# Eight token blocks taken in three parts: mixing, queries, picks and expert gathers of the parts interleaved

## The chip, the cores and the metric

The program runs on one core of a Trainium2 chip. The metric is the device time of one execution in microseconds. TensorE multiplies matrices, VectorE (DVE) and ScalarE (ACT) work on elements, GpSimd (POOL) here mainly issues gathers, SyncE (SP) issues loads and stores.

## The reference

One layer over 1024 tokens of width 1024, all in float32. In short:

```python
h  = layer_norm(x)
hw = h @ w_in                       # [pool 512 | q 512 | k 512 | v 512]
a  = pool_mixer(hw[pool])           # trailing means over 2/4/8/16 tokens minus the token, one 128x128 map a group
b  = stick_breaking(q, k, v)        # 8 heads x 64, strictly causal:
                                    #   z = q.k/8; A = exp(log_sigmoid(z) + sum over later keys of log_sigmoid(-z)); A @ v
x1 = layer_norm(alpha * h + concat(a, b) @ w_out)
# PEER: 8 heads; per head two key halves of 128 keys
s  = (x1 @ w_query) . sub_keys      # top 16 of 128 for each half -> sums of pairs -> top 16 -> expert index, softmax gate
u  = u_table[idx]; hid = x1 . u     # 128 picks a token out of 16384 experts
y  = sum_k gelu(hid_k) * gate_k * v_table[idx_k]
out = layer_norm(alpha * x1 + y)
```

## The kernel before

The tokens form eight blocks of 128. The stages follow one another. First come norm, transposes and the whole input projection (L726) with V (L751) and the pooling. Then comes the attention: query block b meets key blocks b, b-1, ..., 0. Such a meeting is a pair; there are 36, and each is done in two halves of four heads (c = 0, 1), a half step each. In a half step TensorE makes scores (L772), ScalarE makes |z|, exp, log (L565, L567, L569) into a tile `soft`, VectorE makes the softplus (L1024) from it into `sp`, GpSimd adds `sp` into a running sum (L456), TensorE adds both into the score bank (L779, L782), ScalarE takes the exponential (L575), and TensorE multiplies by V (L790). The output projection of block b-1 (L805, w_out resident in SBUF) and its norm (`norm_1`) stand at the start of block b.

Then the queries of all blocks are made (L846), scored (L868), and VectorE picks head by head for all eight blocks (`top16`, L1059 to L1070; candidate sums L1096 to L1105; the table of equalities L1117, which GpSimd multiplies and folds, L469 to L477; the reduction L1076).

After that the blocks are treated in two ways. Blocks 0 to 3 (`GATHERED`) fetch the rows of their picks with indirect DMAs: for every pick of every token one U row and one V row, so one gather fetches 128 rows of 4 KB for one pick number of a block. A unit is one block and one head, 16 picks. VectorE makes a dot product from each U row (`dot`, L1175) and adds each V row into the result (`add_row`, L1183). Blocks 4 to 7 (`DENSE`, 512 tokens) go over all 16384 experts in 128 tiles of 128 experts. For them a table of gates is built first: from one-hot rows (L1141, L1144) TensorE makes the gate matrix of a token (L889), in 64 batches of eight tokens, kept in DRAM (`gates_scratch`). In the dense stage TensorE makes a hidden tile (`hidden_tile`, L903, eight products of 512 columns), ScalarE the gelu (L681), VectorE the product with the gate tile (L1192). Every four tiles TensorE makes eight output banks (`output_bank`, L914), and VectorE adds each into the result in SBUF (L1198).

Unit n of the gathers and group n of four tiles are tied together: there are 32 of each, and VectorE's program holds both in one written order. The order on every engine is the order of the code; semaphores tie the engines. U rows have a ring of four slots, V rows one of eight; GpSimd issues U and V gathers by turns (L494, L499), each after its slot is free. The attention is written out, the dense stage is a hardware loop.

## Time and profile before

| | |
|---|---|
| median of three runs | 3146.14 us (3145.18 to 3147.97) |
| the profiled execution: its own time, its span | 3150.58 us, 3149.0 us |
| granted TensorE clock, mean | 0.965 |
| TensorE (PE) busy | 2781.0 us, 88% of the span |
| VectorE (DVE) busy | 2211.9 us, 70% |
| ScalarE (ACT) busy | 444.8 us, 14% |
| GpSimd (POOL) busy | 1429.4 us, 45% |
| DMA | 788.89 MB, 251 GB/s over the span |

The strips of the page show the stages, 79 us to a digit (busy tenths; the clock in tenths; DMA share; GB/s):

```profile
PE   5999999899776066389999999999999999999995
DVE  4202322317999699558888888888798887888888
PEclk9999999999998599889999999999999999999998
DMA  4111000001000034899999999999999999999995
GB/s 179 47 47 60 34 21 14 16 19 34 27 21 1 0 93 128 260 374 407 408 408 402 405 400 391 408 406 400 367 405 403 409 408 379 407 405 393 405 410 221
```

Projection and attention fill the first eight digits, queries and picks the next five, the gate tables up to the seventeenth, and the dense tiles with the gathers the rest. A busy matmul row is pipelined, so PE busy is an upper figure.

### The profile page before, as it was taken

To read this page: it belongs to the slowest core of one execution; us is meant where nothing else is said; L and a number is where in the kernel's file an instruction comes from. 1 tells how busy PE (TensorE), PEld (TensorE's weight loads), DVE (VectorE), ACT (ScalarE), POOL (GpSimd) and SP (SyncE) were. 2 spreads that over 40 slices of the span, in tenths; PEclk is the share of its full clock that TensorE was granted. 3 is DMA by queue.
4 is the path that set the end of the run, shared out by engine and by line. 5 is a ranking of instruction groups with operands and counts; after the bars stand their busy time and mean duration, and the time that the engine had idled before them with its cause. 6 is when DMAs were issued, how large, how long until landed. Compare 5 with 4: busy or idle time off the path is not lost.

```text
span 3149.0 us, 29435 instructions
## 1 busy us (share of the span) xinstructions
PE 2781.0 (88%) x8252; PEld 1352.2 (43%) x8252; DVE 2211.9 (70%) x4695; ACT 444.8 (14%) x751; POOL 1429.4 (45%) x1149
## 2 busy tenths in 40 slices
PE   5999999899776066389999999999999999999995
PEld 3444444444433055334444444444444444444442
DVE  4202322317999699558888888888798887888888
ACT  1112454540000033300000010000010000000000
POOL 1000121212444500057666656666667665666663
PEclk9999999999998599889999999999999999999998
DMA  4111000001000034899999999999999999999995
GB/s 179 47 47 60 34 21 14 16 19 34 27 21 1 0 93 128 260 374 407 408 408 402 405 400 391 408 406 400 367 405 403 409 408 379 407 405 393 405 410 221
DMA packets 281831, 788.89 MB, mean 251 GB/s; under 512 B 22673, under 2 KB 88977, under 8 KB 281745
## 3 DMA queue, kind: packets, MB, share of 16 engines
q0 software_dynamic: 148608, 541.13, 43.6%
q1 hardware_dynamic: 93568, 141.56, 12.8%
q10 hardware_dynamic: 39568, 105.27, 8.6%
q8 instruction: 26, 0.43, 0.1%
q14 instruction: 61, 0.49, 0.0%
HBM read 741.74 MB, written 46.14 MB: 250 GB/s over the span
## 4 chain that ended last, share of the span: by engine, by line
PE 56%; issue 14%; DVE 11%; DMA 8%; POOL 7%; ACT 3%; DVEq 0%; POOLq 0%; ACTq 0%; SPq 0%
PE bank L914 21%; PE bank L903 20%; DMA arena<-in_peer_u,idx_u 7%; PE bank L726 5%; DVE arena L1144 4%; POOL arena L469 3%; PE bank L805 3%; PE bank L772 3%; DVE arena L1141 2%; PE bank L751 2%; POOL arena L473 2%; DVE arena L1183 1%; DVE arena L1175 1%; ACT arena L575 1%; ACT arena L567 1%
## 5 line engine op out<-in xcount | busy, mean ns | idle before, releaser
L903 PE MATMUL bank<-arena 128*128 128x512 f32 x2048 | 902.3, 594 | 39.5 <-DMA arena<-in_u_tiles 39.5
L914 PE MATMUL bank<-arena 128*128 128x512 f32 x2048 | 901.0, 593 | 9.7 <-DVE arena L1192 9.7
L494 POOL DMA_INDIRECT arena<-in_peer_u,idx_u x512 | 594.6, 1161 | 688.4 <-DVE arena L1175 319.3
L1175 DVE SCALAR_TENSOR_TENSOR arena<-arena 128x1024 f32<-128x1024 f32 x512 | 624.1, 1223 | 236.9 <-DMA arena<-in_peer_u,idx_u 211.1
L1183 DVE SCALAR_TENSOR_TENSOR arena<-arena,act_g 128x1024 f32 (+1 forms) x512 | 658.6, 1286 | 8.9 <-DVE act_g L1167 8.0
L499 POOL DMA_INDIRECT arena<-in_peer_v,idx_v x512 | 570.0, 1113 | 164.9 <-issue 161.6
L903 PEld LDWEIGHTS bank<-arena 128*128 128x128 f32 x2048 | 389.7, 190 | 531.4 <-issue 489.5
L914 PEld LDWEIGHTS bank<-arena 128*128 128x128 f32 x2048 | 389.6, 190 | 501.1 <-issue 487.1
L681 ACT ACTIVATE arena<-bank 128x512 f32<-128x512 f32 x128 | 76.4, 597 | 1476.1 <-PE bank L903 1475.7
L846 PE MATMUL bank<-arena 128*128 128x512 f32 x512 | 223.8, 595 | 1.1 <-ACT arena L584 1.1
L1198 DVE TENSOR_TENSOR arena<-arena,bank 128x512 f32<-128x512 f32 x256 | 167.2, 677 | 70.2 <-PE bank L914 69.9
L469 POOL TENSOR_TENSOR arena<-arena 128x6400 f32<-128x6400 f32 x8 | 100.5, 12565 | 242.6 <-DVE arena L1117 242.6
L889 PE MATMUL bank<-arena 128*128 128x128 f32 x1024 | 132.4, 283 | 74.4 <-ACT arena L642 50.1
L456 POOL TENSOR_TENSOR arena<-arena 128x512 f32<-128x512 f32 x56 | 75.4, 1346 | 269.7 <-PE bank L779 151.2
L726 PE MATMUL bank<-arena 128*128 128x512 f32 x384 | 166.4, 595 | 0.0
L1024 DVE SCALAR_TENSOR_TENSOR arena<-bank,arena 128x512 f32<-128x512 f32 x72 | 49.7, 691 | 159.8 <-ACT arena L569 159.8
L889 PEld LDWEIGHTS bank<-arena 128*128 128x128 f32 x1024 | 120.7, 194 | 86.4 <-ACT arena L642 58.1
L846 PEld LDWEIGHTS bank<-arena 128*128 128x128 f32 x512 | 97.2, 193 | 116.7 <-issue 115.4
L1144 DVE TENSOR_SCALAR arena<-iota_k,arena 128x128 f32<-128x128 f32 x512 | 136.0, 329 | 0.0
L448 POOL MEMSET arena<- 128x512 f32 x16 | 7.9, 526 | 254.9 <-DVE arena L1003 211.8
L1003 DVE TENSOR_SCALAR arena<-bank,pool_bs 128x1024 f32<-128x1024 f32 x4 | 5.4, 1344 | 160.8 <-PE bank L758 160.8
L772 PE MATMUL bank<-arena 128*128 128x128 f32 x576 | 86.3, 299 | 31.9 <-ACT arena L575 16.9
(128 smaller groups left out, 2017.1 us busy)
## 6 DMA issues: line engine op xcount, KB each, us to landing
arena<-in_u_tiles ACTq DMA_DIRECT2D x128, 512.0 KB, 6.8
arena<-in_peer_v SPq DMA_DIRECT2D x32, 2048.0 KB, 15.9
gates_scratch<-arena SPq DMA_DIRECT2D x8, 4096.0 KB, 22.9
arena<-gates_scratch ACTq DMA_DIRECT2D x128, 256.0 KB, 8.3
arena<-in_wq_chunks SPq DMA_DIRECT2D x16, 512.0 KB, 3.3
arena<-in_peer_u,idx_u POOLq DMA_INDIRECT x512, 8.9
arena<-in_peer_v,idx_v POOLq DMA_INDIRECT x512, 9.1
arena<-in_x SPq DMA_DIRECT2D x8, 512.0 KB, 4.1
```

The lines of the kernel that those rows point to most:

```text
L469: pool.tensor_tensor(match4, match4, cand_e[par].unsqueeze(2).broadcast_to([P, BLOCKS, TOPK, CANDS]), ALU.mult).then_inc(match_folded, 1)
L494: pool.indirect_dma_start(u_ring[:, k % U_RING, :], None, peer_u, bass.IndirectOffsetOnAxis(ap=idx_u[:, u_par, k:k + 1], axis=0)).then_inc ...
L499: pool.indirect_dma_start(v_ring[:, k % V_RING, :], None, peer_v, bass.IndirectOffsetOnAxis(ap=idx_v[:, v_par, k:k + 1], axis=0)).then_inc ...
L726: mm = pe.matmul(bank[:, 4 * half + s, :], w_ring[:, s, c, :], hT[:, c, cols(half, HALF)], start=(c == 0), stop=(c == DCH - 1))
L772: mm = pe.matmul(z[:, c, cols(hh)], uqk[:, 8 + h // 2, cols(key)], q_pad[:, h, :], start=(hh == 0), stop=True, skip_group_check=True)
L846: mm = pe.matmul(bank[:, 2 * (s % 2) + half, :], w_ring[:, s, c, :], hT[:, c, cols(half, HALF)], start=(c == 0), stop=(c == DCH - 1))
L889: mm = pe.matmul(bank[:, 2 * slot + t // 4, cols(t % 4)], key2_hot[:, slot, t // 4, t % 4, :], key1_hot[:, slot, t // 4, t % 4, :], start= ...
L903: mm = pe.matmul(bank[:, q % 2, :], ut_ring[:, q % 2, c, :], hT[:, c, DT:SEQ], start=(c == 0), stop=(c == DCH - 1))
L914: mm = pe.matmul(bank[:, 2 + o % OUT_RING, :], act_ring[:, s, cols(o // 2)], vt_ring[:, s, cols(o % 2, HALF)], start=(q == 0), stop=(q == ...
L1144: m = dve.tensor_scalar(key1_hot[:, slot, k // 4, k % 4, :], iota_k[:], pick_rows[:, 0, t * BATCH + k:t * BATCH + k + 1], pick_rows[:, 2, ...
L1175: dve.scalar_tensor_tensor(row, row, 1.0, of_block(x1_all, b), ALU.mult, ALU.mult, accum_out=hid[:, par, k:k + 1]).then_inc(u_free, 1)
L1183: dve.scalar_tensor_tensor(of_block(res, b), v_ring[:, s, :], act_g[:, par, k:k + 1], of_block(res, b), ALU.mult, ALU.add).then_inc(v_free, 1)
```

## The change

The program is written anew in three parts, `PARTS = ((0, 1), (2, 3, 4), (5, 6, 7))`.

- Only the first half of the projection is made ahead; chunks of the second half (tokens 512 to 1023) are placed in the attention of blocks 0 and 1 and behind the queries of part 0.
- Order of TensorE: attention of blocks 0 and 1; queries of part 0; rest of the projection; attention 2 to 5; queries of part 1; attention 6 and 7; then the gate batches, three after each query chunk of part 2.
- VectorE interleaves by a `Filler`: a generator of small pieces, each with an estimated length, out of which `fill(us)` takes pieces until the estimate is used. `early` (picks of part 0 and the 128 dots of block 0) is filled into the attention of blocks 2 to 5, `middle` (picks of part 1) into blocks 6 and 7, `late` into the gate batches (1.4 each) and the dense tiles (12.0 each): the 128 dots of block 1, the picks of part 2 with the 128 V rows of block 1, then the 24 units of blocks 5 to 7.
- Block 0 gets its V rows otherwise. The activations and picks are transposed, so that a gather fetches the 128 picked rows of one token, and TensorE sums them (`lane_products`): four tokens make a lane step of eight products 32 wide with their activations on a diagonal, over 512 columns. 32 such steps stand in the attention of blocks 6 and 7, one a half step, the rest behind it.
- The running sum of the attention moves from GpSimd to VectorE (`add_sum`), and the softplus works in the tile that ScalarE wrote, so `soft` and `sp` are one tile.
- The multiplication in the picks moves from GpSimd to VectorE (L542).
- w_in, w_out and w_query come in chunks of 512 KB through one ring of three slots (`W_ORDER`, 136 chunks), w_out anew for each of the eight blocks.
- Dense are three blocks (2, 3, 4; 384 tokens). Their six output banks stay in PSUM over all 128 tiles, so that the additions L1198 go and one addition at the end remains. Gathered are five blocks. The gate table has 48 batches with two slots for one-hot rows instead of four.
- The V ring has six slots instead of eight. No loop is left; all is written out.

The core of the diff:

```diff
+PARTS = ((0, 1), (2, 3, 4), (5, 6, 7))
+DENSE_FIRST = 2
+DENSE = 3
-HOT_RING = 4
+HOT_RING = 2
-V_RING = 8
+W_RING = 3
+V_RING = 6
...
+    def fill(self, us):
+        self.left += us
+        while self.left > 0 and not self.done:
+            try:
+                self.left -= next(self.pieces)
...
+            def attention(b, between):
+                mask_diagonal(b)
+                softplus(b, 0, 0)
+                softplus(b, 0, 1)
+                between(1.0)
+                if b not in (0, 2):
+                    norm_1(b - 1)
+                for i in range(1, b + 1):
+                    for c in range(HALVES):
+                        add_sum(b, i - 1, c)
+                        between(0.5)
+                        softplus(b, i, c)
+                        between(0.5)
...
+            early = Filler(early_picks())
+            early.fill(70.0)
+            pool_mix(1)
+            early.fill(50.0)
+            for b in (2, 3, 4, 5):
+                attention(b, lambda share: early.fill(2.6 * share))
+            early.finish()
+            act_0()
+            middle = Filler(middle_picks())
+            middle.fill(70.0)
+            for b in (6, 7):
+                attention(b, lambda share: middle.fill(4.0 * share))
+            norm_1(BLOCKS - 1)
+            middle.finish()
...
+            for j in range(TILES):
...
+                dve.tensor_tensor(act_ring[:, j % ACT_RING, :].rearrange("p (b t) -> p b t", b=STAGES),
...
+                late.fill(12.0)
...
+            def gather_lane(v, t):
+                need(pool, lanes_done, (v - V_RING) // LANES + 1)
...
+            def lane_products():
+                for s in range(P // LANES):
+                    pe.wait_ge(diag_made, s // QUARTER + 1)
+                    for half in range(2):
+                        for j in range(LANES):
+                            v = LANES * s + j
+                            if half == 0:
+                                pe.wait_ge(v_loaded[v % V_RING], 16 * (v // V_RING + 1))
+                            mm = pe.matmul(bank[cols(j, 32), V_BANK + half, :], diag[s // QUARTER % 2][:, s % QUARTER, j, :],
...
+            def output_tile(j):
+                pe.wait_ge(vt_loaded[j % VT_RING], 16 * (j // VT_RING + 1))
+                pe.wait_ge(act_made, j + 1)
+                for o in range(OUTS):
+                    mm = pe.matmul(bank[:, 2 + o, :], act_ring[:, j % ACT_RING, cols(o // 2)], vt_ring[:, j % VT_RING, cols(o % 2, HALF)],
+                                   start=(j == 0), stop=(j == TILES - 1), skip_group_check=True)
```

TensorE in the attention. In the kernel before, inside a block (L772 scores, L779 and L782 sums, L790 product with V):

```order
L790 MATMUL bank<-arena 64x128 x4
L772 MATMUL bank<-arena 128x128 x4
L779 MATMUL bank<-arena,neg_tri 128x512
L782 MATMUL bank<-arena,neg_ones 128x512
L790 MATMUL bank<-arena 64x128 x4
L772 MATMUL bank<-arena 128x128 x4
L779 MATMUL bank<-arena,neg_tri 128x512
L782 MATMUL bank<-arena,neg_ones 128x512
```

In the changed kernel, in block 6 (L1215 scores, L1223 and L1226 sums, L1319 a lane step, L1237 product with V):

```order
L1319 MATMUL bank<-arena 32x512 x8
L1237 MATMUL bank<-arena 64x128 x4
L1215 MATMUL bank<-arena 128x256 x2
L1223 MATMUL bank<-arena,neg_tri 128x512
L1226 MATMUL bank<-arena,neg_ones 128x512
L1319 MATMUL bank<-arena 32x512 x8
L1237 MATMUL bank<-arena 64x128 x4
L1215 MATMUL bank<-arena 128x256 x2
L1223 MATMUL bank<-arena,neg_tri 128x512
L1226 MATMUL bank<-arena,neg_ones 128x512
```

A lane step stands between the sums and the product with V of each half step, so what it waits for holds up the next scores too.

VectorE in the attention. In the kernel before, the end of a norm, ten half steps, and the mask of the next block:

```order
L955 SCALAR_TENSOR_TENSOR arena<-arena,rstd 128x1024
L1024 SCALAR_TENSOR_TENSOR arena<-bank,arena 128x512 x10
L1016 TENSOR_TENSOR bank<-bank,cap 128x512 x2
L1024 SCALAR_TENSOR_TENSOR arena<-bank,arena 128x512 x2
L1029 SCALAR_TENSOR_TENSOR arena<-arena,bank 128x1024
```

In the changed kernel, in block 5 (L448 softplus, L465 the running sum, L563 a dot of block 0):

```order
L448 SCALAR_TENSOR_TENSOR arena<-bank,arena 128x512
L465 TENSOR_TENSOR arena<-arena 128x512
L563 SCALAR_TENSOR_TENSOR arena,hid<-arena 128x1024
L448 SCALAR_TENSOR_TENSOR arena<-bank,arena 128x512
L563 SCALAR_TENSOR_TENSOR arena,hid<-arena 128x1024
L465 TENSOR_TENSOR arena<-arena 128x512
L563 SCALAR_TENSOR_TENSOR arena,hid<-arena 128x1024
L448 SCALAR_TENSOR_TENSOR arena<-bank,arena 128x512
L563 SCALAR_TENSOR_TENSOR arena,hid<-arena 128x1024
L465 TENSOR_TENSOR arena<-arena 128x512
```

The sum has come to VectorE, and pieces of the filler stand between sum and softplus and behind the softplus.

VectorE in the dense stage. In the kernel before, within a unit (L1175 dot, L1183 row, L1192 product with the gate tile, L1198 addition of an output bank; ISA and REGISTER_ALU are register work):

```order
L1192 TENSOR_TENSOR arena<-arena 128x512
L1196 REGISTER_ALU
L1198 TENSOR_TENSOR arena<-arena,bank 128x512
L1196 REGISTER_ALU
L1198 TENSOR_TENSOR arena<-arena,bank 128x512
L1173 ISA
L1175 SCALAR_TENSOR_TENSOR arena,hid<-arena 128x1024
L1182 REGISTER_ALU
L1183 SCALAR_TENSOR_TENSOR arena<-arena,act_g 128x1024
L1175 SCALAR_TENSOR_TENSOR arena,hid<-arena 128x1024
L1182 REGISTER_ALU
L1183 SCALAR_TENSOR_TENSOR arena<-arena,act_g 128x1024
```

In the changed kernel, one tile of the units of blocks 5 to 7 (L735 product with the gate tile, L563 dot, L630 row):

```order
L735 TENSOR_TENSOR arena<-arena 128x384
L563 SCALAR_TENSOR_TENSOR arena,hid<-arena 128x1024
L630 SCALAR_TENSOR_TENSOR arena<-arena,act_g 128x1024
L563 SCALAR_TENSOR_TENSOR arena,hid<-arena 128x1024
L630 SCALAR_TENSOR_TENSOR arena<-arena,act_g 128x1024
L563 SCALAR_TENSOR_TENSOR arena,hid<-arena 128x1024
L630 SCALAR_TENSOR_TENSOR arena<-arena,act_g 128x1024
L563 SCALAR_TENSOR_TENSOR arena,hid<-arena 128x1024
L630 SCALAR_TENSOR_TENSOR arena<-arena,act_g 128x1024
L563 SCALAR_TENSOR_TENSOR arena,hid<-arena 128x1024
```

Between two tiles VectorE has nine dots and rows instead of eight, and no additions of output banks.

## Rows read from the trace of the kernel before

**Rows 1.** Windows by stage: time and instructions of each engine, clock, DMA share, GB/s.

```profile
300.00:660.00 360.00, 327.57 (x1534) 177.10 (x1533) 96.18 (x145) 176.03 (x293) 76.25 (x64) 0.98 0.06 21
1082.00:1308.00 226.00, 135.23 (x1036) 123.09 (x1036) 209.00 (x586) 71.45 (x132) 8.74 (x2) 0.95 0.44 130
1308.00:1345.00 37.00, 0.41 (x1) 0.41 (x2) 0.17 (x1) 8.64 (x9) 3.87 (x4) 0.51 0.94 270
1600.00:1900.00 300.00, 300.00 (x700) 132.82 (x700) 252.01 (x352) 19.46 (x33) 189.47 (x171) 1.00 1.02 401
```

**Rows 2.** Windows of 5 us within the dense stage, same columns.

```profile
1905.00:1910.00 5.00, 5.00 (x13) 2.24 (x12) 4.40 (x7) 0.00 (x0) 3.78 (x5) 1.00 1.03 411
1955.00:1960.00 5.00, 5.00 (x13) 2.19 (x12) 4.74 (x7) 0.60 (x1) 3.84 (x4) 1.00 1.03 410
```

**Rows 3.** Chain of work that ended last: start, duration, what.

```profile
68.19 144.22 PE bank L726 x336
...
419.29 14.75 PE bank L805 x32
474.92 13.74 PE bank L805 x32
```

**Rows 4.** Timeline of ScalarE in block 6: start, duration, instruction.

```profile
567.24 0.60 ACT L565 ACTIVATE arena<-bank 128x512 f32<-128x512 f32 x1 [1.25 <-PE bank L772]
...
568.53 0.72 ACT L569 ACTIVATE arena<-arena,one_col 128x512 f32<-128x512 f32 x1
```

**Rows 5.** Timeline of VectorE in block 6, softplus of two half steps.

```profile
565.54 0.69 DVE L1024 SCALAR_TENSOR_TENSOR arena<-bank,arena 128x512 f32<-128x512 f32 x1 [4.31 <-ACT arena L569]
569.29 0.69 DVE L1024 SCALAR_TENSOR_TENSOR arena<-bank,arena 128x512 f32<-128x512 f32 x1 [3.05 <-ACT arena L569]
```

**Rows 6.** Timeline of VectorE: norm of block 7, then a head's picks.

```profile
695.77 1.22 DVE L1029 SCALAR_TENSOR_TENSOR arena<-arena,bank 128x1024 f32<-128x1024 f32 x1 [18.74 <-PE bank L805]
...
701.13 1.28 DVE L955 SCALAR_TENSOR_TENSOR arena<-arena,rstd 128x1024 f32<-128x1024 f32 x1 [0.16 <-DVE rstd L954]
715.13 1.68 DVE L1059 MAX8 arena<-bank 128x8 f32<-128x128 f32 x8 [12.71 <-PE bank L868]
...
725.57 0.23 DVE L1094 CAST arena<-arena 128x128 f32<-128x128 uint32 x1
...
742.48 0.23 DVE L1094 CAST arena<-arena 128x128 f32<-128x128 uint32 x1
...
745.14 0.21 DVE L1059 MAX8 arena<-arena 128x8 f32<-128x50 f32 x1
```

**Rows 7.** Groups by line and shape: busy, mean ns, idle before.

```profile
L1192 DVE TENSOR_TENSOR arena<-arena 128x512 f32<-128x512 f32 x128 | 89.3, 698 | 0.0
L772 PE MATMUL bank<-arena 128*128 128x128 f32 x576 | 86.3, 299 | 31.9 <-ACT arena L575 16.9 <-ACT arena L555 11.1 <-issue 1.9
...
L1117 DVE TENSOR_TENSOR arena<-iota_k,arena 128x6400 f32<-128x6400 f32 x8 | 54.5, 6818 | 0.0
...
L790 PE MATMUL bank<-arena 128*64 128x128 f32 x576 | 45.9, 286 | 0.0
...
L1076 DVE TENSOR_REDUCE arena<-arena 128x128 f32<-128x1664 f32 x8 | 15.1, 1886 | 22.9 <-POOL arena L477 21.9
```

**Rows 8.** U gathers (L494), whole run: issue to landing.

```profile
DMA to landing us min/median/max: 4.4/8.9/17.8
```

**Rows 9.** V gathers (L499), window 3085 to 3120: issue to landing.

```profile
DMA to landing us min/median/max: 5.6/6.1/6.5
```

**Rows 10.** Timeline of VectorE in the dense stage: dot, row, gate product.

```profile
1848.20 1.23 DVE L1175 SCALAR_TENSOR_TENSOR arena<-arena 128x1024 f32<-128x1024 f32 x1
...
1849.35 1.28 DVE L1183 SCALAR_TENSOR_TENSOR arena<-arena,act_g 128x1024 f32 x1
1850.55 0.72 DVE L1192 TENSOR_TENSOR arena<-arena 128x512 f32<-128x512 f32 x1
```

**Rows 11.** Timeline of VectorE at the end: the first statistics of the tail.

```profile
3120.01 0.69 DVE L939 BATCH_NORM_STATS2 stats<-arena 128x6 f32<-128x512 f32 x1
```

More of the change, by code:

```diff
@@ new lines, in _ @@
+            for b in (2, 3, 4, 5):
+                attention(b)
+            queries(1)
+            pe.wait_ge(act0_ready, 1)
+            pe.transpose(bank[:, Q_BANK[0], 0:P], hid0[:], ident[:])
+            pe.transpose(bank[:, Q_BANK[1], 0:P], idx0_f[:], ident[:]).then_inc(act0_turned, 1)
+            pe.wait_ge(pool_mixed, 2 * GROUPS)
+            lanes = Filler(lane_products())
+            for b in (6, 7):
+                attention(b, beside=lambda: lanes.fill(1.8))
+            output_projection(BLOCKS - 1)
```

1830 lines of the change are left out of this document (977 added, 853 removed).

## The prediction

> **What bounds the kernel now.** I read the stages first, by engine [rows 1]. In the attention (300 to 660 us) TensorE is busy 327.57 of 360 us. While gate tables are built (1082 to 1308) VectorE is busy 209.00 of 226 us, 3.53 us for each of 64 batches. From 1345 on the dense tiles and the gathers run together: TensorE is busy 300.00 of 300 us, and the DMA share is 1.02 at 401 GB/s. So two resources are full there at once. The fine windows [rows 2] say what kind of full: 411 and 410 GB/s at a share of 1.03, and the thirty other windows between 1905 and 2065 stand at 398 to 411. A flat line while demand goes up and down is a cap. I take 406 GB/s for a long stretch. TensorE's need fits it by chance: a tile there costs 32 instructions of 0.429 us (144.22 us for 336, [rows 3]), 13.73 us, and moves eight gathers of 0.524 MB, two weight tiles of 0.524 MB and 0.262 MB of gates, 5.5 MB, which is 401 GB/s.
>
> So the question is what each stage of the new kernel costs on VectorE, on TensorE and in bytes. Prices: a float32 product is two instructions, 0.858 us at 512 columns, in proportion for fewer. A dot is 1.15 us (1848.20 to 1849.35) and a row addition 1.20 (1849.35 to 1850.55) [rows 10]. A norm with its residual is 6.6 us (695.77 to 701.13 and 1.28) [rows 6]. One half of a key search over 8 blocks is 10.4 us (715.13 to 725.57), 1.3 a block; candidate lists are at most 2.7 us (742.48 to 745.14), taken as 2.0 for two or three blocks [rows 6]. The equality table is 6.82 us for 6400 elements and a reduction 1.89 for 1664 [rows 7]; the multiplication is priced like the equality, and the search among 50 candidates lies between nothing and the 128-wide one's 1.3 a block, taken as 0.8. With 0.5 us a search for links a head of two blocks comes to 16.4 us and one of three to 22.7.
>
> **The change stage by stage**, as a time line from the span's start.
>
> To 161. The first half of the projection: the fourth chunk starts at 68.19 [rows 3] and ends at 75; eight chunks of 6.87 are 55, four V products 27.5, pool 3.4.
>
> To 278. Blocks 0 and 1: eight late chunks 55, three pairs at 7.5 (two half steps of 3.75, [rows 5]) 22, two output projections 31, drains 9. A projection was 16 products, 13.75; its weights now come in eight chunks through a ring of three, which a load of 4.4 us and 1.72 of use would pace at 16.3. I take 15.5.
>
> To 446. Queries of part 0: 16 x (3.43 + 0.43) = 62, to 340. The rest of the projection, 58, to 398. VectorE meanwhile picks, then waits for x1 rows that come only behind the last query chunk. Then it stands in `early.fill(50.0)` (17 dots, about 22 us of picks) with attention block 2 behind it: 47, uncovered by TensorE. A dot with only U gathers in flight is paced by the ring of four: landing 4.4 us [rows 8] to 6.1 [rows 9], plus dot and handshake 1.4, over four, is 1.45 to 1.9; taken 1.5.
>
> To 684. Blocks 2 to 5. Before, a block was 55.63 us from projection to projection (419.29 to 474.92, i = 4, [rows 3]): 13.75, four pairs of 7.5, 11.9 of head and drain. Now VectorE does the sum and the softplus, and ScalarE's three activations (567.24 to 569.25, 2.0 us, [rows 4]) wait for the sum, as they write into the same tile. A half step on VectorE is sum 0.65, wait 2.15, softplus 0.65, filler about 1.2: 4.7, a pair 9.4. A block is 15.5 + 6.6 (norm, now ahead of the sum) + 9.4 per pair + 8.3: 59, 68, 77 for blocks 3 to 5, and 34 for block 2, which has no projection. Bounds of a pair: 7.5 and 12.
>
> To 812. `early.finish()` has 61 dots and two heads left: 92 + 33 = 124, longer than the 92 of the queries of part 1 beside it. 4 for the turn of the activations.
>
> To 872. `middle.fill(70.0)`: 2.6 heads, 60, with block 6 behind it. TensorE has one projection as cover.
>
> To 1135. Blocks 6 and 7 carry one lane step a half step. A step needs four V rows in a ring of six: two of them can be issued only when the step before is done. The second issue is 1.3 us later, landing 4.4 to 6.1, product 1.7: 7.6 to 9.2; taken 8.3, against 3.75 before and 5.7 for VectorE with fillers. 13 pairs x 16.6 = 216, heads and drains 47.
> The price of a lane step on TensorE is not in the trace. Eight 512-column products in a row would be 6.9 us; the nearest row is the value product, where two 64-wide column groups alternate: 576 instructions busy 45.9 us against 86.3 for 576 full-width ones of the same columns (L790, L772, [rows 7]). Halves nearly double; I take quarters as fourfold, 1.7. At 6.9 a half step would be 10.3, and the stage with its end +65.
> The Trainium skill says (TensorEngine Tiling (Array Packing), Theoretical Speedup) up to 4x for a dimension of at most 32, which is the 1.7; but also (Tiling Modes, Key Properties) that a change of mode drains TensorE, and each step changes it twice. The trace agrees with the first as far as 64 wide.
>
> To 1200. Output projection 15.5, five lane steps left 42, then splitting and turning the picks 8.
>
> To 1433. 48 gate batches: 3.53 becomes 3.4 + 1.15 for a dot, 4.6; 221. 12 for the last store and the first gate load; before this gap was 37 [rows 1].
>
> The dense stage, 128 tiles. TensorE needs 8 x 0.644 + 6 x 0.858 = 10.3 us a tile: 1316 against 1758 before, and the additions of outputs (256 on VectorE) go. But gathers are 640 U and 640 V instead of 512 and 512. Outside the stage lie 128 U, 128 V and 50 dots; 974 stay, nearly as many as before. The numbers in the code (12.0 estimated us of VectorE a tile) deal them out unevenly. (a) Tiles 0 to 8: 78 dots, U only. Ring of four under tile traffic, landing about 6.5: 2.0 a dot, 156. (b) To tile 41: eight heads 182, 128 rows at 1.22 156, gate products (0.7 x 3/4) 16: 354, VectorE; DMA needs only 270 of it. (c) Tiles 41 to 127: 756 gathers and 87 tiles of 1.245 MB (the gates are 0.197 now) are 504.7 MB, at 406 GB/s 1243 us, 14.3 a tile; VectorE needs 11, TensorE 10.3. Both wait for DMA. Norms among it 10, last rows 15. Sum 1778, to 3211.
> The Trainium skill (DMA: Bandwidth & Descriptors, Where 436 GB/s comes from) puts the port ceiling at 435, an estimate of 1160 for (c), and the HBM share of one core at about 358, an estimate of 1410. The trace lies between and decides.
>
> End: before, five norms took 29 us (3120.01 to 3149, [rows 11]); four and three residuals 28. Sum 3239 against a span of 3149.0. Its own time lay 1.6 above the span and 4.4 above the median, so 3236; forecast 3240, 3.0% slower. The dense stage is 1778 against 1775 (from 1345 to 3120), so the gain of 3/8 of the output work is not paid out; the front is 1433 against 1345.
>
> **Rivals.**
> A, faster. The attention hides its fillers: the waits of VectorE and of the lane steps run beside each other and pairs stay near 7.5. For it: VectorE is busy 96 of 360 us there [rows 1]. Against it: the sum now stands ahead of the activations on the same tile, and a lane's landing has nothing to shorten it. All of it is 14 x 1.9 + 13 x 9.1 = 145 less: 3095. It decides where the 54 half steps average under 4.7 instead of 6.4. 13%.
> B, slower yet. Phase (c) is paced by the rings, not by bytes: with four U slots a pair is (landing + 2.7) / 4, 2.9 us at the median landing 8.9, 3.6 at 11.7; maximum 17.8 [rows 8]. At 3.6 the 384 pairs take 1382: 3380. 13%.
> C, tiles at VectorE's 11 us because DMA gives more than 410: 128 x 11 + 15 = 1423: 2885. It needs over 500 GB/s; rows 2 speak against it. The page's 435 would give 3157. 3%.
> D, lane steps not concurrent: 3305. 9%.
>
> **Numbers.** Forecast 62%, A 13, B 13, C 3, D 9. Own spread of the forecast: lanes 40 each way, pairs 30, phase (a) 40, (c) 50: about 90, 3150 to 3330. With A and B mostly in: 3120 to 3390. What the measurement tells from no change is 0.2%, 6 us. Faster: A, C and 1 in the forecast's tail, 17%; same 4%; slower 79%.
>
> **What would show it.** Stages by windows: dense stage near 1780 with DMA share 1.0 and TensorE busy about 70% in its last 1250 us, and a DMA share near 0.75 in the part with picks. VectorE's waits there on gathers, not on TensorE. Half steps of 4.7 in blocks 2 to 5 and 8.3 in 6 and 7, TensorE waiting there for the V gathers. TensorE idle about 50 us before block 2 and before block 6. If phase (c) stays under 12 us a tile, or the front ends before 1330, the forecast is wrong.

## The result and the profile after

The changed kernel takes 3356.61 us (median of 4 runs, 3350.85 to 3361.27); the kernel before, on the same chip, 3145.66 (3144.55 to 3147.97). The ratio is 1.0662, 95% interval 1.0649 to 1.0675. The direction was forecast, but the size was not: the forecast was 94 us slower and it came out 211 us slower. The time lies above the forecast's own spread (3150 to 3330) and only within the wider 3120 to 3390 that takes in rivals A and B. So 117 us are to be explained.

The page of the changed kernel: span, busy time of the engines, strips (84 us to a digit), DMA:

```profile
span 3353.1 us, 25070 instructions
PE 2570.7 (77%) x7931; PEld 1316.5 (39%) x7931; DVE 2323.8 (69%) x4966; ACT 420.6 (13%) x779; POOL 1513.6 (45%) x1312
PE   6999657792588868876788988777878778787773
DVE  5024666577845369956788887777877777776779
PEclk9999879996799979988899998898889988888986
DMA  5144554377366757798768569999999999999997
GB/s 205 51 144 163 190 175 131 121 281 245 119 232 227 247 193 277 286 333 308 289 234 313 226 256 358 406 398 400 394 404 403 402 405 392 404 363 395 404 406 269
DMA packets 306674, 959.44 MB, mean 286 GB/s; under 512 B 28656, under 2 KB 83696, under 8 KB 305008
```

Beside the strips of before: the DMA is now used from the third digit on, as the change has it, but never full ahead of the dense stage, and in the 19th to 24th digit (the first third of the dense stage) its share lies at 5 to 8 tenths and its rate falls to 226 GB/s. Before, once full it stayed full. TensorE is busy 210 us less (2781.0 before) and nowhere full for long. The mean granted clock fell from 0.965 to 0.899.

The same by stage (columns as in [rows 1]):

```profile
446.00:684.00 238.00, 185.11 (x708) 95.59 (x708) 137.53 (x327) 95.71 (x159) 43.70 (x41) 0.93 0.46 153
684.00:872.00 188.00, 104.91 (x359) 62.92 (x358) 145.35 (x488) 19.48 (x38) 69.92 (x60) 0.78 0.66 229
872.00:1150.00 278.00, 218.69 (x928) 80.60 (x928) 141.59 (x522) 78.43 (x130) 106.22 (x109) 0.93 0.64 213
1150.00:1231.00 81.00, 51.90 (x145) 13.82 (x145) 36.53 (x118) 3.37 (x8) 26.42 (x22) 0.78 0.68 230
1231.00:1461.00 230.00, 194.35 (x1139) 152.56 (x1140) 211.15 (x532) 70.65 (x132) 82.54 (x50) 0.97 0.76 272
1461.00:1632.00 171.00, 111.14 (x266) 53.88 (x264) 99.75 (x164) 3.92 (x8) 85.80 (x78) 0.86 0.91 325
1632.00:2041.00 409.00, 356.93 (x914) 179.80 (x915) 345.61 (x932) 23.18 (x42) 153.96 (x129) 0.94 0.69 267
2400.00:2800.00 400.00, 318.44 (x773) 156.44 (x772) 310.25 (x406) 16.70 (x39) 280.51 (x242) 0.90 1.03 402
```

They are: attention blocks 2 to 5; dots and queries of part 1; attention blocks 6 and 7; the end of block 7; gate batches; the dense stage with the 78 dots of block 1 (a), with picks and rows of block 1 (b), and a piece of the rest (c). VectorE's first product with a gate tile (L735) starts at 1461.42, the 42nd at 2039.15, the last at 3299.59. Against my time line:

| stretch | forecast | measured | more |
|---|---|---|---|
| front, to VectorE's first gate product | 1433 | 1461 | 28 |
| (a) 78 dots, U gathers alone | 156 | 171 | 15 |
| (b) eight heads of picks, 128 rows | 354 | 409 | 55 |
| (c) the rest, to the tail | 1268 | 1286 | 18 |

Together 116; the tail is 26 against 28. In (c) the rate is 402 GB/s from 2400 to 2800 and 395 over the whole of 2041 to 3300, where 406 stood in the sum. TensorE is busy 80% of (c), not the 70% of the forecast; it runs at a granted clock of 0.90 there.

What (b) looks like, in windows within one head's cycle of 51 us (picks, then 16 rows in a burst):

```profile
1744.00:1756.00 12.00, 12.00 (x33) 6.12 (x32) 11.69 (x38) 0.49 (x1) 0.00 (x0) 0.99 0.00 1
1762.00:1792.00 30.00, 22.53 (x60) 11.26 (x59) 22.22 (x49) 1.47 (x3) 17.04 (x14) 0.94 1.03 409
```

While VectorE picks, all slots of all rings are filled and nothing moves: 1 GB/s. In the burst everything is asked for at once, at 409 GB/s and a share of 1.03, the cap of [rows 2], while VectorE works 22 of 30 us. My sum had compared the two resources over the whole stretch (354 of VectorE, 270 of DMA) and taken the larger. That holds only if the smaller one can work ahead, and six V slots are 7 us of work for VectorE, no more.

The waits of the whole run (engine, line, releaser: us, times, longest) name the other stretches:

```profile
POOL arena L861 <- DVE arena L563: 783.1, 276, 58.9
DVE arena L563 <- DMA arena<-in_peer_u,arena: 411.0, 288, 5.6
PE bank L1390 <- DVE arena L735: 289.5, 74, 14.3
POOL arena L876 <- PE bank L1319: 226.9, 31, 61.2
```

VectorE waits 411 us for U rows; GpSimd waits 783 for a free U slot. The last row is the lane steps: GpSimd waits for TensorE to free V slots. In blocks 6 and 7 one half step reads so, on GpSimd and TensorE (timelines):

```profile
938.28 0.94 POOL L876 DMA_INDIRECT arena<-in_peer_v,arena  x1 [4.03 <-PE bank L1319]
939.53 0.94 POOL L876 DMA_INDIRECT arena<-in_peer_v,arena  x1 [0.30 <-issue]
...
938.53 1.13 PE L1215 MATMUL bank<-arena 128*128 128x256 f32 x4
939.50 1.02 PE L1223 MATMUL bank<-arena,neg_tri 128*128 128x512 f32 x2
...
941.31 2.19 PE L1319 MATMUL bank<-arena 128*32 128x512 f32 x6
944.90 1.90 PE L1319 MATMUL bank<-arena 128*32 128x512 f32 x10 [1.41 <-DMA arena<-in_peer_v,arena]
946.74 0.66 PE L1237 MATMUL bank<-arena 128*64 128x128 f32 x8
```

The step of 936.11 ends at 938; only then the last two of the next four rows are asked for, the second at 939.53; TensorE takes up the rest of its step at 944.90 and needs 1.90 for ten instructions. A half step is 8.69 (softplus at 933.12 and 941.81), close to the 8.3 of the prediction and by its mechanism.

### The profile page after: what moved, and what is told of

Its sections match the earlier page's. It is cut to its first block, busy times and chain, and to the rows that moved or that the text cites. A ratio compares the mean times of both kernels' runs of the same rounds, so it can differ in the third digit from the quotient of the medians.

```text
span 3353.1 us, 25070 instructions
## 1 busy us (share of the span) xinstructions
PE 2570.7 (77%) x7931; PEld 1316.5 (39%) x7931; DVE 2323.8 (69%) x4966; ACT 420.6 (13%) x779; POOL 1513.6 (45%) x1312
## 3 DMA queue, kind: packets, MB, share of 16 engines
q8 instruction: 63, 1.03, 0.1%
## 4 chain that ended last, share of the span: by engine, by line
DMA 35%; DVE 21%; PE 17%; POOL 16%; issue 9%; ACT 2%; DVEq 0%; SPq 0%; ACTq 0%; POOLq 0%
DMA arena<-in_peer_u,arena 24%; DMA arena<-in_peer_v,arena 8%; POOL arena L861 8%; POOL arena L898 7%; PE bank L1167 5%; DVE arena L563 4%; PE bank L1297 3%; PE bank L1319 2%; PE bank L1251 2%; DVE arena L724 2%; DMA arena<-in_w_out 2%; PE bank L1180 2%; DVE arena L670 1%; DVE arena L539 1%; PE bank L1371 1%
## 5 line engine op out<-in xcount | busy, mean ns | idle before, releaser
L861 POOL DMA_INDIRECT arena<-in_peer_u,arena x640 | 790.6, 1235 | 1125.9 <-DVE arena L563 783.1
L563 DVE SCALAR_TENSOR_TENSOR arena<-arena 128x1024 f32<-128x1024 f32 x640 | 781.0, 1224 | 449.3 <-DMA arena<-in_peer_u,arena 411.0
L1390 PE MATMUL bank<-arena 128*128 128x512 f32 x1536 | 778.7, 662 | 289.8 <-DVE arena L735 289.5
L1382 PE MATMUL bank<-arena 128*128 128x384 f32 x2048 | 715.9, 505 | 103.8 <-DMA arena<-in_u_tiles 52.9
L898 POOL DMA_INDIRECT arena<-in_peer_v,arena x512 | 578.9, 1131 | 367.6 <-DVE arena L670 222.2
L630 DVE SCALAR_TENSOR_TENSOR arena<-arena,act_g 128x1024 f32<-128x1024 f32 x384 | 493.2, 1284 | 5.5 <-DMA arena<-in_peer_v,arena 0.8
L876 POOL DMA_INDIRECT arena<-in_peer_v,arena x128 | 133.5, 1043 | 256.1 <-PE bank L1319 226.9
L1297 PE MATMUL bank<-arena 128*128 128x384 f32 (+1 forms) x768 | 230.5, 454 | 1.8 <-issue 1.2
L670 DVE SCALAR_TENSOR_TENSOR arena<-arena 128x1024 f32<-128x1024 f32 x128 | 164.4, 1284 | 57.6 <-DMA arena<-in_peer_v,arena 49.7
L1319 PE MATMUL bank<-arena 128*32 128x512 f32 x512 | 134.0, 688 | 56.5 <-DMA arena<-in_peer_v,arena 56.1
L1167 PE MATMUL bank<-arena 128*128 128x512 f32 x384 | 168.5, 597 | 0.5 <-issue 0.5
L448 DVE SCALAR_TENSOR_TENSOR arena<-bank,arena 128x512 f32<-128x512 f32 x72 | 49.8, 691 | 151.6 <-ACT arena L983 151.4
L1223 PE MATMUL bank<-arena,neg_tri 128*128 128x512 f32 x144 | 82.8, 659 | 93.4 <-DVE arena L448 93.4
L1251 PE MATMUL bank<-arena 128*128 128x512 f32 x256 | 122.9, 626 | 21.0 <-DMA arena<-in_w_out 20.0
L1215 PE MATMUL bank<-arena 128*128 128x256 f32 x288 | 90.2, 446 | 53.4 <-ACT arena L989 42.5
L1371 PE MATMUL bank<-arena 128*128 128x128 f32 x768 | 92.4, 277 | 27.3 <-issue 27.3
```

The source lines that it names most:

```text
L563: dve.scalar_tensor_tensor(row, row, 1.0, x1_row(b), ALU.mult, ALU.mult, accum_out=into).then_inc(u_free, 1)
L630: dve.scalar_tensor_tensor(res[b], v_ring[:, v % V_RING, :], act_g[:, u % 2, k:k + 1], res[b], ALU.mult, ALU.add).then_inc(v_free, 1)
L670: dve.scalar_tensor_tensor(res[1], v_ring[:, v % V_RING, :], hid1[:, k:k + 1], res[1], ALU.mult, ALU.add).then_inc(v_free, 1)
L861: pool.indirect_dma_start(u_ring[:, d % U_RING, :], None, peer_u, bass.IndirectOffsetOnAxis(ap=idx_all[:, b * PICKS + col:b * PICKS + col ...
L876: pool.indirect_dma_start(v_ring[:, v % V_RING, :], None, peer_v, bass.IndirectOffsetOnAxis(ap=idx0_t[:, t:t + 1], axis=0)).then_inc(v_loa ...
L898: pool.indirect_dma_start(v_ring[:, v % V_RING, :], None, peer_v, bass.IndirectOffsetOnAxis(ap=idx_all[:, n:n + 1], axis=0)).then_inc(v_lo ...
```

## Experiments

Theory T: the dense stage lost its time where gathers stand still beside picks, and everywhere else two of four limits take turns: bytes (402 GB/s), the latency of a ring divided by its slots, VectorE's sum, GpSimd's queue. Rivals are given with each run. Times are medians; "less" is against 3357 unless said otherwise. The kernel before, run beside each, lay at 3145.66 to 3149.13, so a difference of 3 us says nothing. In this section tiles are counted by VectorE's gate products (L735 and its like).

**Rows of block 1 between the pieces of the picks.**

```
-  for k in range((h - 1) * TOPK, h * TOPK): row_1(k); yield 1.35
-  if h < PEER_HEADS: yield from pick_head(2, h)
+  for cost in pick_head(2, h):
+      yield cost
+      # 2 or 3 of the 128 rows after each of the 49 pieces
```

> Changed from the changed kernel: the 128 row additions of block 1 no longer stand in bursts of 16 behind each head's picks, but between the seven pieces of the picks of seven heads. Theory T (the picks part, tiles 8 to 41, took 409 us instead of 354 because the rings are full while VectorE picks, so the DMA stands still there and is saturated in the burst behind): the part falls to about 355 and the kernel by about 50, to 3300; the landing of the V rows there falls from 8 us to about 6, and no window of 12 us shows a DMA share of 0. Rival R (VectorE's own work and its semaphores set the part, my prices for the picks were too low): the part stays at 409 within 8, the kernel within 10 of 3357.

3305.43 us, 51 less. The same 12 us window as above, and the whole part:

```profile
1744.00:1756.00 12.00, 10.84 (x30) 5.24 (x29) 11.65 (x30) 0.49 (x1) 6.81 (x5) 1.00 0.94 313
1640.00:1990.00 350.00, 337.08 (x906) 171.57 (x905) 336.53 (x896) 20.57 (x37) 184.94 (x124) 1.00 0.84 301
```

The DMA works during picks (0.94), and tiles 9 to 41 take 350 us instead of 403, with VectorE busy 337 of 350. So 354 was the right price for VectorE's work, and the order of that work cost 53. The V rows land after 6.7 us at the median there instead of 8.6. This is the largest missing term, shown.

**Eight U slots from dot 192 on, four V tile slots instead of eight.** `u_ring` gets four slots of the V tile ring's memory; the slot and the round of a dot are counted anew from dot 192.

> Changed: from the third set of dots on the U gathers go through eight slots instead of four; the ring of V tiles shrinks from eight to four for it. Theory T (the last 87 tiles are paced by bytes, 402 GB/s): they stay at 14.8 us a tile within 2%, the landings of the gathers grow from 10 to about 17 us, the kernel stays within 20 of 3357. Rival R (my rival B in a small size: the ring of four and its latency pace them): they fall to 12.5 us a tile or less, the kernel to about 3150 to 3200. A shorter V tile ring could cost a few tens of us in either case.

3321.34 us, 35 less, more than the 20 that theory T allowed. Tiles 0 to 9 take 139 us instead of 175, tiles 9 to 41 take 383 instead of 403, and tiles 41 to 127 14.83 us each instead of 14.66, with U landings of 14.3 at the median instead of 10.2. More slots help where U gathers run alone (a), and do nothing where bytes are full (c): the rows just land later. The 20 us in (b), where no dot runs, are put down to the shorter V tile ring, the edit's only other part: VectorE waits 27.5 us for V rows there instead of 48.8, as fewer weight tiles are fetched in the burst. That reason is argued, not shown. Rival B's mechanism (four slots pace (c)) falls.

**Half V rows in blocks 5 to 7.** Left out: half the bytes of each of these 384 gathers. Each fetches 2 KB pieces of the table seen as half rows.

```
-  pool.indirect_dma_start(v_ring[:, v % V_RING, :], None, peer_v, ...)
+  wide = v < V_UNITS
+  pool.indirect_dma_start(v_ring[:, v % V_RING, 0:D if wide else HALF], None,
+                          peer_v if wide else peer_v.rearrange("e (r d) -> (e r) d", r=2), ...)
```

> Changed: the V gathers of the three gathered blocks fetch only half rows (the values are then not the reference's); VectorE adds whole rows as before. In the last 87 tiles this takes 384 x 0.26 = 101 MB out of 505. Theory T (bytes): at 402 GB/s these tiles need 1005 us instead of 1256, 11.6 us each, and VectorE's 11 is nearly the bound then: the kernel falls by 220 to 250, to about 3110 to 3140. Rival R (ring latency or VectorE already paces): under 60 us gained, the DMA share falls to 0.8.

3299.82 us (one run), 57 less: a tile of (c) takes 13.92, not 11.6. The window from 2400 to 2800, its waits, and the gathers' DMA queue there:

```profile
2400.00:2800.00 400.00, 325.68 (x813) 161.40 (x814) 326.17 (x430) 17.99 (x42) 301.20 (x253) 0.91 0.93 336
```

```profile
DVE arena L563 <- DMA arena<-in_peer_u,arena: 72.4, 48, 5.2
...
POOL arena L861 <- DVE arena L563: 31.8, 33, 6.0
```

```profile
q0 software_dynamic: 28340, 99.49, 69.7%
```

The changed kernel's queue has 126.25 MB at 79.9% there. 21% fewer bytes take only 13% less of the DMA's time, so short rows are dearer by the byte and my 11.6 was too low; and with a share of 0.93 the DMA isn't the only bound any more. Rival R's time (under 60 gained) is met, its share of 0.8 is not. Bytes were a bound, since taking some away gained where more slots gained nothing, but another one stood right behind. Which one, the next run asks.

**Half V rows and eight U slots.** The two edits together.

> Half V rows for blocks 5 to 7 again (values not the reference's), now with eight U slots from the third set of dots on. Half rows alone brought 13.85 us a tile where bytes would give 11.6. Rival L (what was left was the landing over the ring of four U slots: VectorE waited 72 of 400 us for U rows): tiles fall to about 12. Rival G (it was GpSimd's queue: 1.19 + 0.30 us a gather, 8.83 gathers a tile, 13.2): they stay at 13.2 or more, with the queue of GpSimd without a wait.

3191.89 us (one run); 13.32 a tile. The window from 2400 to 2800:

```profile
2400.00:2800.00 400.00, 339.53 (x870) 172.51 (x869) 343.90 (x454) 18.39 (x42) 316.64 (x272) 0.93 0.99 365
```

and GpSimd's groups there (gathers: busy, mean ns, idle before and its releasers):

```profile
L926 POOL DMA_INDIRECT arena<-in_peer_v,arena x136 | 161.4, 1187 | 42.0 <-issue 40.6 <-DVE arena L654 1.5
L888 POOL DMA_INDIRECT arena<-in_peer_u,arena x136 | 156.0, 1147 | 41.4 <-issue 38.4 <-DVE arena L587 3.0
```

GpSimd now waits 4.5 of 400 us for a slot: its queue is full, since 272 gathers of 1.17 us with 0.30 between them are 399 us. In the changed kernel 242 gathers are 281 busy and 73 between, 354 of 400, 13.0 us a tile. So behind the bytes at 14.66 a tile stand GpSimd's queue at 13.0, TensorE at 11.7 (318 of 400) and VectorE at 11.4 (310 of 400). My sum had not priced the queue at all. One thing stays open: a gather is issued in 0.94 us where little moves (the rows of 938 above) and in 1.17 here, and the DMA share is 0.99, so part of the queue's length may itself be the full DMA.

**Lane gathers through eight slots.** Six V slots and the U slots 2 and 3, which stand empty then.

```
-  need(pool, lanes_done, (v - V_RING) // LANES + 1)
-  pool.indirect_dma_start(v_ring[:, v % V_RING, :], ...).then_inc(v_loaded[v % V_RING], 16)
+  need(pool, lanes_done, (v - L_RING) // LANES + 1)      # L_RING = 8
+  pool.indirect_dma_start(lane_tile(v), ...).then_inc(lane_loaded[v % L_RING], 16)
```

> Changed: the V gathers of block 0 (the lane steps beside attention blocks 6 and 7) go through eight slots, six V and two U slots that stand empty then, so that two whole steps of four fit. Theory T (a step of 8.8 us is the latency: two of its four rows are issued only when the step before has freed their slots): half steps with lanes fall from 8.8 to about 6, the six steps behind the attention from 10.3 to about 6 each (four issues at 1.24 on the queue are 5), together about 95 us, the kernel to about 3260. Rival R (the lane products themselves, with the change of mode on TensorE, cost the difference): half steps stay above 8, the kernel above 3335.

3287.78 us, 69 less. The half steps of blocks 6 and 7 fall from 8.8 to 6.0 at the median and from 8.4 to 6.2 on the average (in block 7 the softplus from 1003.76 to 1084.83, 13 intervals, 6.2; in block 6 6.1), the first gate batch starts at 1158 instead of 1231. The lane step's price was its latency, as forecast; its products on TensorE cost 1.9 us. It gave 69 instead of 95. What holds the rest is argued, not shown: VectorE's own half step, and issues 1.24 us apart, four to a step.

**No filler ahead of block 2.** The line `early.fill(50.0)` is taken out.

> Changed: the filler of 50 estimated us of picks and dots ahead of attention block 2 is left out; its 17 dots and 1.5 heads then run as fillers in the attention or in the finish behind block 5. Theory T (VectorE is the serial resource of this stretch, so work moved out of a gap comes back later): the start of block 2 comes 40 to 47 earlier, the finish takes about as much more, the kernel gains 0 to 15. Rival R (my prediction's word for it, a stall of 47 uncovered by TensorE): the kernel gains 40 or more.

3356.29 us, no change. Block 2 starts 52 earlier (first softplus 392 instead of 444), and block 5's last one comes 52 earlier too (616 instead of 668), but the first gate batch starts at 1235 instead of 1231: all of it is given back by then, in the finish behind block 5 by the order of the code. My 47 us "uncovered by TensorE" stood in the sum rightly, but it was no cost of this line: it is VectorE's work, in series wherever it stands.

**Dots of blocks 5 to 7 among the picks, their rows behind them all.** Each head's 48 dots go with 16 rows of block 1. The order of GpSimd's gathers (shortened):

```
+            for m in range(3 * PICKS):
+                gather_u(U_UNITS + m, ...)
+                k = m // 3 + AHEAD                       # AHEAD = 5, V_RING = 6
+                if m % 3 == 2 and k < PICKS:
+                    gather_v(PICKS + k, PICKS + k)
```

> Changed in the dense stage alone: the 48 dots of a head of blocks 5 to 7 and 16 rows of block 1 are dealt among the picks of the next head, so that gathers are in flight while VectorE picks; the 384 row additions of blocks 5 to 7 follow behind all dots, with one activation over all dots. The same work, gathers and bytes. Theory T (the DMA stands still while VectorE picks, about 23 us a head, and bytes bound the rest): the dense stage of 128 tiles has 1866 us, of which 7 x 23 = 161 without gathers; it falls by 100 to 150, the kernel to 3205 to 3255. Rival R (half rows gained only 57 where bytes promised 230, so the issue of gathers on GpSimd, 1.24 us at least and up to 2, is the bound too): the stage is then 974 gathers at 1.45 = 1412 and more, also reached; the kernel still falls by over 100. Rival R2 (picks, dots and rows are VectorE's serial sum, and moving them gains nothing): within 20 of 3357 less the 51 that spreading the rows gave.

3468.49 us, 112 more; every theory missed. Tiles 9 to 41 take 467 instead of 403 and later tiles 15.1 instead of 14.66. Windows within the part with dots among picks, then within the part of V rows alone; then a wait from 1700 to 2500:

```profile
2041.00:2400.00 359.00, 277.25 (x687) 136.43 (x686) 266.39 (x562) 11.77 (x24) 203.59 (x168) 0.90 0.90 326
3200.00:3440.00 240.00, 164.35 (x375) 78.36 (x373) 195.23 (x169) 9.33 (x17) 166.05 (x141) 0.84 0.97 364
```

```profile
DVE arena L562 <- DMA arena<-in_peer_u,arena: 208.2, 147, 6.5
```

The DMA never stands still now, and is never full either. I had seen the idle DMA and overlooked what keeps it busy: gathers in flight. Two things hold them down beside the picks. With a landing of 6.5 and 1.4 of dot, four U slots give 2.0 us a dot. And a V gather is issued five rows ahead into a ring of six, so it waits until VectorE has added a row; GpSimd works in order, so the U gathers behind it wait too. Among the waits of tiles 9 to 41 (1642 to 2109):

```profile
POOL arena L902 <- DVE arena L661: 86.7, 43, 6.0
POOL arena L865 <- DVE arena L562: 70.3, 37, 4.6
```

The first is a V gather waiting for a row of block 1, the second a U gather waiting for a dot. With lane gathers through eight slots:

> Both edits together: dots of blocks 5 to 7 dealt among the picks, and lane gathers through eight slots (alone minus 69). The two lie in stretches apart, so they should add: the run of the mixed order alone minus 69 within 8, about 3150 if the mixed order gives 140. If the gain does not add, the dense stage starts earlier but waits for something that the front sets.

3402.35, 66 less than without, so the front's gain adds. With eight U slots on top:

> The former one with eight U slots from the third set of dots on (alone minus 35). There dots come in runs of 48 with few rows between, paced by the landing over the ring: with four slots (6 to 9 + 1.4) / 4 = 1.9 to 2.6 us a dot, with eight the queue's own 1.24 to 1.5. Theory T: 30 to 80 less than with four slots. Rival R (bytes or VectorE set that part): within 15 of it.

3338.76, 64 less again, as expected, but for the most part elsewhere. In the profiled runs tiles 0 to 9 take 140 us instead of 175, as in the run of the U slots alone; tiles 9 to 41 take 464 instead of 470; behind them a tile is 14.83 instead of 15.23. So twice the U slots hardly help where dots stand among picks. GpSimd's wait with V gathers there (1532 to 1996) has grown from 80.4:

```profile
POOL arena L939 <- DVE arena L695: 144.4, 35, 9.1
```

No run changes that order of gathers alone, so how the 467 us divide between the U slots and the V gathers in the way stays open.

**The three edits that gained alone, together.**

> The three edits that gained alone, together, on the changed kernel: rows of block 1 between the pieces of the picks (alone 51 less), lane gathers through eight slots (69 less), eight U slots from the third set of dots on (35 less). They act in three stretches (picks part, attention 6 and 7, dots alone), so they should add: 155 less, 3202 within 12, still behind the kernel before. If the last 87 tiles are bound by bytes, none of the three moves them: 14.6 us a tile.

3207.75: they add within 6 us. Stretches by tile: 142, 350, and 14.78 a tile, where none of the three gained.

**Dense stage ordered by head.** The core of the edit (shortened below): picks of three heads among the last 72 dots of block 1; then units of one head and one block, a head's three blocks in turn, each dot with a row of the unit before, rows of block 1 in between, and a piece of the picks for three heads ahead every six dots. Gates are normed a head at a time. The residual rows of blocks 5 to 7 take the place of two V tile slots.

```
-  for u in range(UNITS): yield from unit(u)          # unit: block u // 8, head u % 8
+  for kind, u, k in unit_jobs():                     # unit: block u % 3, head u // 3
+      if kind == "dot":
+          dot(U_UNITS + dots, unit_of(u)[0], hid[:, u % 2, k:k + 1]); dots += 1
+          if dots % 6 == 0: yield next(picks, 0.0)
+      elif kind == "row": add_row(unit_of(u)[0], act_g[:, u % 2, k:k + 1])
+      elif kind == "row_1": add_row(1, hid1[:, k:k + 1])
```

> The dense stage ordered by head: picks of three heads run among the 71 dots left of block 1, the picks of the other five among the dots of blocks 5 to 7, a head of all three blocks after the other, and every 16 dots go with 16 to 22 row additions, so that both rings are in flight while VectorE picks; residual rows of blocks 5 to 7 sit where V tiles were, six V tile slots instead of eight. Same gathers, bytes and products. Theory T (no DMA at rest beside picks): the first dots as before, then 896 gathers and some 115 tiles at 402 GB/s: 470 + 143 MB, 1525 us; the dense stage falls from 1866 to about 1700, the kernel to 3190. Rival G (the queue of GpSimd: a gather takes 1.19 us and 0.30 to the next, 1.49): 896 x 1.49 = 1335, no bound. Rival R (runs of U alone lost what the last mixed order gained; if pairs of rings don't matter either): above 3300.

3230.36 us, 126 less than the changed kernel, 40 more than I expected. From tile 9 on the DMA is full to the end:

```profile
1460.00:1620.00 160.00, 135.98 (x352) 68.66 (x351) 122.56 (x332) 14.83 (x22) 82.22 (x64) 0.96 0.89 317
1620.00:3160.00 1540.00, 1287.95 (x3195) 640.72 (x3193) 1289.68 (x2048) 81.74 (x167) 1075.99 (x887) 0.92 1.02 394
```

Tiles 0 to 9 take 122 us instead of 175, tiles 9 to 41 take 401 with more of the work in them, and behind them a tile takes 13.74 instead of 14.66. Gathers in flight beside the picks were what was missing, and now bytes are the bound from tile 9 on: 394 GB/s where I had counted with 402. With lane gathers through eight slots:

> The order by head with lane gathers through eight slots (69 less alone): the run by head minus 69 within 8, about 3120 by theory T, which would lie below the kernel before (3146).

3157.42: 73 less, the gains add. Ratio to the kernel before 1.0035 (1.0021 to 1.0049).

**The end of attention block 7.** VectorE picks ahead of the last norm; one lane step of TensorE behind each chunk of the last output projection. On the changed kernel, and on the version by head:

> The changed kernel with only the edit at the end of attention block 7: lane steps between the chunks of the last projection, picks ahead of the last norm. The stretch from the last softplus to the first gate batch took 82 us, where I had said 65. Here the steps are paced at about 9 by the ring of six, so TensorE waits for rows inside the projection; theory S: the stretch falls by 25 to 30, the kernel to about 3330. Rival (ring of six sets it anyway: six steps of 10 in a row from 1150 on, wherever they stand): 15 to 20 gained.

3364.29, 8 more, where 15 to 30 less was expected.

> The order by head with lane gathers through eight slots (3157), and at the end of attention block 7: the last lane steps of TensorE stand between the chunks of the last output projection, and VectorE picks while it waits for that projection (26.6 us of idle at 1085 to 1111). Theory S (the stretch behind the attention is a chain in series: projection, then the lane steps with their rows asked for too late, 37 us, and picks behind the norm): the front ends 25 to 30 earlier, the kernel at 3127 to 3132. Rival R (the x1 rows, queries and batches behind it are bound by something else that then shows, or GpSimd's queue with its 24 issues of 1.24 sets the lane steps wherever they stand): under 12 gained.

3159.23, no change. TensorE's timeline of the latter shows why:

```profile
1092.14 2.21 PE L1370 MATMUL bank<-arena 128*32 128x512 f32 x16
1094.29 1.98 PE L1300 MATMUL bank<-arena 128*128 128x512 f32 x4
1096.20 1.04 PE L1370 MATMUL bank<-arena 128*32 128x512 f32 x2
...
1102.04 1.59 PE L1370 MATMUL bank<-arena 128*32 128x512 f32 x2 [2.64 <-DMA arena<-in_peer_v,arena]
```

The first step's rows had landed (16 instructions in 2.21), the next step's had not, and one chunk of 1.98 is no cover for rows that land 4 to 8.5 us after their issue (L876 in the changed kernel). Each step then stands in the projection's way, and the norm waits 32 us for it. Theory S falls; the ring's latency sets this stretch.

**The same, two by two, with a fuller dense stage.** First the dense stage: 16 estimated us of late work ahead of the first tile, 12.2 instead of 12.0 for each.

> The former, and in the dense stage: 16 estimated us of dots and picks stand ahead of the first tile product, where VectorE waited 18.7 us for the first gate tiles, and a tile takes 12.2 instead of 12.0 estimated us of late work, so that fewer row additions (16 and two norms, 29 us) are left behind the last tile. Expected: 15 (wait filled) and 8 (end) less than the former, less what bytes take back: 10 to 20 less, about 3113. If bytes bound from the first tile on, under 8 less.

3151.94, 7 less, below the 10 to 20: the wait for the first gate tiles is filled, and most of it is taken back by the bytes behind it. Then the lane steps two by two:

> The last version, with the six late lane steps two by two: two (their eight rows have landed) ahead of the last output projection, two in its middle, two behind it, so that GpSimd fetches the next eight rows (8 x 1.24 and a landing of 4 to 5, some 15 us) while TensorE computes. One by one between all chunks each step waited for its own rows, 8.5 us a step, and the norm for the projection, 32 us. Expected: the first gate batch 15 to 20 earlier than 1157, the kernel at 3152 less 15 to 20, 3132 to 3137, below the one before. Rival: bytes bound the dense stage, but a front that ends earlier is passed on in full; if it isn't, another wait (x1 rows, weights) takes its place and the gain is under 8.

3141.59, 10 less, where 15 to 20 was expected; the first gate batch starts 7.6 earlier (1149.5 instead of 1157.1). The ratio to the kernel before is 0.9979 (0.9970 to 0.9989): the split into three dense and five gathered blocks can be as fast as the old one or a hair faster, once its order keeps gathers in flight. So the 211 us were the order of work (126 by head, some 17 in the last two edits) and the slots of the lane gathers (73), not the split. The kernel before had no such repairs of its own.

## Why the prediction was right and wrong

Right, with the size: the half steps of blocks 2 to 5 (4.6 against 4.7) and of 6 and 7 (8.4 on the average, 8.8 at the median, against 8.3), and their reason, an unhidden sum and two V rows asked for too late. Block 2's filler stood in the time line rightly: the first softplus of block 2 starts at 443.81 (446). That of block 6 starts at 881.87 (872), so the stretch of blocks 2 to 5 with the dots and queries of part 1 was some 12 too short. The main reason for "slower" holds: what TensorE saves in the dense stage is not paid out, since bytes are full there. (c) was 14.66 a tile against 14.3, the rate 402 over 400 us instead of 406 GB/s: 18 us in all. VectorE's 11 and TensorE's 10.3 a tile were 11.4 and 11.7 of work.

A rule of the Trainium skill that I had weighed stands (TensorEngine Tiling (Array Packing), Theoretical Speedup): up to 4x for 32-wide column groups. The trace agrees: sixteen 512-column instructions took 1.92 to 2.21 us, where sixteen of 0.429 would be 6.9. The change of mode that the prediction also weighed can be read too, and is small. In the timeline above a full-width row behind a full-width one starts 0.16 us before the modelled end of the row ahead (L1215 at 938.53 for 1.13, L1223 at 939.50). Behind a change of column width it starts only 0.06 before it (L1319 at 944.90 for 1.90, L1237 at 946.74). So a change costs some 0.1 us, by these modelled ends, in a half step of 8.7.

Wrong, by the step that failed:
- (b), "354, VectorE; DMA needs only 270 of it": 409. This is the step that failed most. VectorE's 354 was right (350 for tiles 9 to 41 when the rows are spread, against 403). What failed is the maximum over the stretch: the rings hold 6 V rows and 4 U rows, so the DMA can't use the picks' time, and the burst behind each head runs at the cap. It cost 55 us; spreading the rows gave 53 back.
- (a), 2.0 a dot: 2.19. The landing of 6.1 at the median was below my 6.5, but the landings are uneven. At the start VectorE's timeline shows 2.56 from dot to dot, with a wait of 1.33 at each: the row asked for at 1473.66 is taken up at 1482.40, 8.7 us later. Eight slots take 36 out of it. 15 us.
- The end of block 7, 65: 82. I had priced five lane steps at 8.3; six were left, at some 9 us (1168 to 1222), and the norm and the turning of picks stand behind them. 17 us.
- The first tile, 12: 21. VectorE waits 19.1 for the first gate tiles. The rest of the front's 28 is the gate batches at 4.33 instead of 4.6 (12 less) and the attention blocks with what stands between them (14 more).
- Rival B stood at 3380, near the time, by luck and with its mechanism in the wrong place: the rings don't pace (c), they pace (a) and starve (b). Its chance should have gone to the stretches where one table is gathered alone.
- GpSimd's queue was in no term. It costs nothing yet (13.0 under 14.66 a tile), but it is what would have stood there next.

Left open: how much of GpSimd's 1.17 us a gather is the full DMA; why the clock is lower; what holds a half step at 6.0 once its rows come in time; and how the slower order of dots among picks divides between U slots and V gathers in the way.

## What to carry to other kernels

Two resources in a stage may be compared by their sums only if the ring between them holds enough to ride out the longest stretch in which one of them isn't asked; otherwise sum each phase by its own slower one. What keeps a full DMA full is the number of gathers in flight, so deal work that asks for nothing (picks) in pieces among work that asks for both tables; runs of one table leave the other's slots of little use, and the first repair here, which filled the idle time with such runs, made it 112 us slower. Where one queue issues both in order, a gather without a slot also holds up those behind it. A gain that is latency over slots, one that is order and one in another stretch add up, and each can be priced alone.

## What the runs showed of the hardware

- The DMA stood at 402 and 403 GB/s and a share of 1.03 over 400 us (2400 to 2800) with four and with eight U slots; U landings grow from 10.2 to 14.3 us with more of them. The Trainium skill (DMA: Bandwidth & Descriptors, Where 436 GB/s comes from) has 435 for the ports and about 358 for one core's share of HBM; the measured rate lies above the second for over a millisecond (395 from 2041 to 3300).
- Half rows (2 KB) cost more by the byte than whole ones: 336 GB/s at a share of 0.93, where whole rows gave 402 at 1.03.
- A gather's issue on GpSimd is 0.94 us and 0.30 to the next in a light stage, 1.09 (V) and 1.24 (U) at the mean from 2400 to 2800 in the dense stage.
- TensorE's change between column groups of 32, of 64 and the full width cost some 0.1 us each in the changed kernel (0.06 against 0.16 us of overlap with the modelled end of the row ahead).
- The granted clock was 0.90 in the dense stage, where TensorE waits for tiles, against 1.00 before, where it was busy 300 of 300 us [rows 1].
